# A weight split moved across the seam between head pairs, the bonus in another buffer, and an output copy moved up, in the recurrent stage of a hybrid decoder step

### What is the reference?

```python
def rwkv7_mix(rw, wkv0, ...):                      # W = 1024, 16 heads of 64
    ...
    def step(S, inp):
        r_t, w_t, k_t, v_t, av_t, bv_t = inp
        sa = jnp.einsum('bhvk,bhk->bhv', S, av_t)
        S = S * w_t[:, :, None, :] + sa[..., None] * bv_t[:, :, None, :] + v_t[..., None] * k_t[:, :, None, :]
        return S, jnp.einsum('bhvk,bhk->bhv', S, r_t)
    S, ys = lax.scan(step, wkv0.astype(f32), seq)
    ...
    yn = ((y - mu) * lax.rsqrt(var + GN_EPS)).reshape(B, T, W) * lnx_w.astype(f32) + lnx_b.astype(f32)
    bonus = jnp.sum(r_h * k_h * r_k.astype(f32), axis=-1, keepdims=True) * v_h
    out = (yn + bonus.reshape(B, T, W)) * g
...
a_out, wkv_new = rwkv7_mix(...)
b_out, v_rows = sgu_mix(...)
c_out = mem_xattn(...)
br = jnp.einsum('btnw,nwd->btnd', stack([a_out, b_out, c_out], axis=2), p['w_branch'])
gates = jax.nn.sigmoid(gt.reshape(B, T, N_BRANCH, D_MODEL))
mix = jnp.sum(gates * br, axis=2) @ p['w_out']
```

### What does the change do?

Four things. (1) The low part that closed a pair (`weights_low(5)`) is done in the next pair instead (`weights_low(-1)`, the same unit), behind the evictions of ABt, ABs, beCt and beCs and the addition into `t_rt`, ahead of the copies of A2 and B2. For the first pair the stage ahead leaves it out, and for the stage behind the last pair `branch_dve` does it. (2) ScalarE evicts the bonus sums into `t_ck`, which is free at that time, instead of `bon`, and no longer waits for the previous pair's `gated_out`. (3) VectorE's multiplication that makes the bonus reads `t_ck` and writes `bon`; it stands behind `weights_low(-1)`, ahead of A2's copy, where it stood behind B4's before. (4) The copy of the output `y_` out of bank 6 stands ahead of `prepare_rest` (three operations for the next pair) instead of behind it.

```diff
         def beside_dve(dve):
             def unit(n):
-                lo_unit(dve, U_W + n + 2)
+                if n + 1 < UNITS_W:
+                    lo_unit(dve, U_W + n + 2)
...
                 tt(c5(t_rt), c5(t_ad), bmid(m_id[:, :], NC), ALU.add)
+                weights_low(-1)
+                dve.wait_ge(S("turned_out"), OUT0_A + N_OUT_A * i + OUT_A["bonus"] + 1)
+                tt(bon, t_ck, row_(i + 16), ALU.mult)
                 plain(t_a2, "A2")
                 plain(t_b2, "B2")
...
                 plain(t_bd, "B4")
-                dve.wait_ge(S("turned_out"), OUT0_A + N_OUT_A * i + OUT_A["bonus"] + 1)
-                tt(bon, bon, row_(i + 16), ALU.mult)
                 prepare_norm(dve, vv, i + 1)
...
                 prepare_kk(dve, vv, i + 2)
-                prepare_rest(dve, vv, i + 1)
                 dve.wait_ge(S("y_ps"), i + 1)
                 vv.do(dve.tensor_copy(y_, bank[6][:, 0:T]), "y_out")
+                prepare_rest(dve, vv, i + 1)
                 ps("g")
...
                 tt(row_(i), ym, bon, ALU.add, "gated_out")
-                weights_low(5)
...
                 ps("bonus")
-                act.wait_ge(S("gated_out"), j)
-                aa.do(act.activation(bon, pbank("bonus")[:, 0:T], ACT.Copy), "turned_out")
+                aa.do(act.activation(t_ck, pbank("bonus")[:, 0:T], ACT.Copy), "turned_out")
...
         def branch_dve(dve, vv):
+            lo_unit(dve, U_BR[0] + 1, 6, 8)
             dve.wait_ge(S("bh_ready"), 2)
```

### What did one profiled run look like?

One profiled execution on the slowest core, in us unless ns is written; L12 is line 12 of the kernel. 1 busy time (PEld: TensorE's weight loads), 2 busy tenths in 40 slices (PEclk: granted clock), 3 DMA queues, 4 the chain that ended last, 5 costly groups with the idle time before them and its releaser, 6 DMA issues.

```text
span 2413.5 us, 48839 instructions
## 1 busy us (share of the span) xinstructions
PE 2351.0 (97%) x19616; PEld 2252.7 (93%) x19616; DVE 1473.5 (61%) x2125; ACT 879.6 (36%) x1048; POOL 131.3 (5%) x203
## 2 busy tenths in 40 slices
PE   8999999999999999999999998999999999999999
PEld 6899989898888888888999988999999999999998
DVE  5644544566677666776535457665666666566676
ACT  6443344343332233322434344333333333333334
POOL 3000011000000010000001010000000000000003
PEclk9999999999999999999999999999999999999999
DMA  7554487342333243332445633444444444444443
GB/s 267 185 165 142 160 285 251 97 140 90 99 100 96 85 137 96 100 96 86 151 153 160 197 105 105 157 140 143 158 151 149 147 156 140 143 157 151 152 145 110
DMA packets 282189, 346.67 MB, mean 144 GB/s; under 512 B 6957, under 2 KB 240733, under 8 KB 280907
## 3 DMA queue, kind: packets, MB, share of 16 engines
q1 hardware_dynamic: 271883, 307.66, 39.6%
q0 software_dynamic: 9712, 36.30, 4.5%
q10 hardware_dynamic: 464, 0.79, 0.1%
HBM read 333.83 MB, written 10.89 MB: 143 GB/s over the span
## 4 chain that ended last, share of the span: by engine, by line
PE 82%; DVE 10%; issue 4%; ACT 1%; DMA 1%; DVEq 1%; SPq 0%; ACTq 0%
PE bank L246 19%; PE bank L255 19%; PE bank L247 19%; PE bank L227 4%; PE bank L229 4%; PE bank L228 4%; PE bank L1193 3%; DVE work L911 2%; ACT hi L211 1%; DVE lo L218 1%; PE bank L1210 1%; PE bank L511 1%; DVE work L1025 1%; PE bank L512 1%; PE bank L518 1%
## 5 line engine op out<-in xcount | busy, mean ns | idle before, releaser
L218 DVE TENSOR_TENSOR lo<-raw,hi 128x2048 fp32r<-128x2048 f32 x286 | 655.8, 2293 | 502.9 <-ACT hi L211 485.6
L246 PE MATMUL bank<-ah,hi 128*128 128x320 f32 x3200 | 957.4, 313 | 0.2 <-DVE al L532 0.2
L247 PE MATMUL bank<-al,hi 128*128 128x320 f32 x3200 | 945.9, 309 | 0.0
L211 ACT ACTIVATE hi<-raw 128x2048 fp32r<-128x2048 f32 x286 | 548.0, 1916 | 935.1 <-PE bank L255 681.1
L246 PEld LDWEIGHTS bank<-ah,hi 128*128 128x128 f32 x3200 | 601.0, 188 | 15.4 <-issue 13.3
L247 PEld LDWEIGHTS bank<-al,hi 128*128 128x128 f32 x3200 | 601.4, 188 | 0.4
L255 PE MATMUL bank<-ah,lo 128*128 128x320 f32 x3200 | 545.4, 311 | 2.5 <-DVE lo L218 2.5
L255 PEld LDWEIGHTS bank<-ah,lo 128*128 128x128 f32 x3200 | 486.4, 188 | 7.4 <-DVE lo L218 4.1
L227 PE MATMUL bank<-bh,hi 128*128 128x320 f32 x704 | 218.7, 311 | 0.2 <-DVE work L2410 0.2
L229 PE MATMUL bank<-bh,lo 128*128 128x320 f32 x704 | 217.5, 309 | 0.0
L228 PE MATMUL bank<-bl,hi 128*128 128x320 f32 x704 | 217.5, 309 | 0.0
(11 more groups left out here) (386 smaller groups left out, 2090.7 us busy)
## 6 DMA issues: line engine op xcount, KB each, us to landing
raw<-in_w_in SPq DMA_DIRECT2D x98, 1024.0 KB, 5.3
raw<-in_w_up SPq DMA_DIRECT2D x88, 1024.0 KB, 5.1
raw<-in_w_down SPq DMA_DIRECT2D x44, 1024.0 KB, 5.1
raw<-in_w_branch SPq DMA_DIRECT2D x24, 1024.0 KB, 5.5
raw<-in_w_out SPq DMA_DIRECT2D x16, 1024.0 KB, 5.4
raw<-in_w_mem_k SPq DMA_DIRECT2D x8, 1024.0 KB, 5.8
raw<-in_w_mem_v SPq DMA_DIRECT2D x8, 1024.0 KB, 5.2
work<-in_cache_mem_k POOLq DMA_DIRECT2D x8, 1024.0 KB, 6.0
```

The lines of the kernel that those rows point to most:

```text
L211: act.activation(hi[c % NS][:, :], raw[c % 2][:, :], ACT.Copy).then_inc(S("hi_done"), 1)
L218: dve.tensor_tensor(lo[c % NS][:, :], raw[c % 2][:, :], hi[c % NS][:, :], ALU.subtract)\
L246: pe.matmul(out, w, xh[:, 8 * h + k, :], start=h + k == 0, stop=False)
L247: pe.matmul(out, w, xl[:, 8 * h + k, :], start=False, stop=False)
```

### How fast was the old version?

| | before |
|---|---|
| median of 3 runs | 2416.08 us (2415.68 to 2416.69) |
| the profiled execution's own time | 2415.23 us |
| span of the profile | 2413.5 us |
| mean granted TensorE clock | 0.996 |
| PE busy | 2351.0 us (97%) |
| DVE busy | 1473.5 us (61%) |
| ACT busy | 879.6 us (36%) |
| recurrent stage, 550 to 1150 us: PE, DVE, ACT busy | 576.23, 418.55, 182.82 of 600 us |

### Did it help?

The kernel now needs 1.2% more time.

| | before | after |
|---|---|---|
| median | 2415.98 us | 2444.57 us (2442.04 to 2445.78, 4 runs) |
| ratio | 1 | 1.0117, 95% interval 1.0099 to 1.0134 |
| span of the profile | 2413.5 us | 2444.1 us |
| mean granted TensorE clock | 0.996 | 0.984 |
| PE, DVE, ACT busy | 2351.0, 1473.5, 879.6 us | 2370.3, 1473.6, 879.6 us |

What follows compares the result with a forecast made beforehand. TensorE was taken to bound the recurrent stage, through stalls in its order. Seams +7.7 us, first pair +3.3 and output copy -4.5 made +6.5, of which 6 was kept: 2422.0 us, range 2416 to 2427.

Steps and rivals of the forecast that it cites:

- the place and the kind of the stall: At the seams, TensorE wants the moved split before A2, but score evictions delay it: a 3.7 us stall at each.
- The two waits of 1.3 us a seam: TensorE's waits for ScalarE's ssq eviction and VectorE's A2 copy, 1.3 us each; both were to go, 2.6 us a seam.
- The rival of a shorter stall: Split reaches TensorE sooner at seams: 2.2 us stall, 0.4 us gained each, kernel about 2410 us; faster by over 0.2%: 0.08.
- the gain of the earlier output copy: Once a pair, TensorE's 0.56 us wait for the output copy goes: 8 x 0.56 = -4.5 us.
- the sum: Seams +7.7 us, first pair +3.3, output copy -4.5: +6.5 us, of which 6 was kept for small overlaps.
- what the late split costs at full clock: Seams: 3.7 us stall less 2.6 us of removed waits, +1.1 each, seven times +7.7; first pair +3.3 us.
- The other half of the idea: At seams, the bonus eviction no longer waits for the previous pair's gated output, removing TensorE's 1.3 us ssq wait.

### Why was the prediction wrong?

The forecast was 2422.0 us, 6 us more than before, within 2416 to 2427; measured were 2444.6 us. The main cause of the 28.6 us is the weight split in its new place: TensorE, the engine that bounds the stage, stands idle 3.5 us in the first pair and 4.3 us at each of the seven seams, and its granted clock is halved behind each of these waits. Moving the split alone, and nothing else, took the kernel from 2416.3 to 2441.1 us. Putting surplus matmuls into that wait, with the split exactly as late, kept the clock full and took 15.4 us off.

1. Right: the place and the kind of the stall. It was read from the rows before that TensorE asks for the split ahead of the products A2 while VectorE is still copying earlier products out of TensorE's banks (the evictions), and the longest wait after is this one. The two waits of 1.3 us a seam are gone, as forecast. The rival of a shorter stall (2.2 us a seam) did not come.
2. Right: the gain of the earlier output copy, forecast at 4.5 us. With this part alone the kernel took 2410.6 us, 5.3 us less than before (2.9 to 7.7 by the interval); the traces show 0.57 us a pair.
3. Wrong, and the step that failed: the sum took every matmul behind the stall at the duration it had before. It had a term for idle time and none for the clock. The trace after shows the granted clock at half for the 6 us behind each wait (0.51 from 1031 to 1037 us), with 38 small products in 2.29 us where 40 took 1.38. With surplus matmuls in the wait a seam took 17.85 us and not 19.88, so the half clock costs 2.03 us a seam; in the first pair 19.06 against 16.84, 2.2 us. Together 7 x 2.03 + 2.2 = 16.4 us, more than half of the loss. The Trainium skill, in "TensorE: Matmul & The Clock Gate", section "What's actually happening", says that "the default state is throttled, and activity releases the throttle"; these traces agree, with 0.51 behind the idle stretch and 1.00 where surplus matmuls fill it.
4. Mis-sized: what the late split costs at full clock. Forecast at +1.1 us a seam and +3.3 us in the first pair, it measured 17.85 - 16.01 = +1.84 us and 16.84 - 13.15 = +3.7 us, together 16.6 us where 11.0 were summed. This alone breaks the range: with the wait filled and the clock full the kernel still took 2429.2 us. The wait itself was 4.34 us and not 3.7. The forecast let the evictions start where the split had stood, 0.19 us behind VectorE's last operation of the pair; they start 0.54 us behind it, and from the last addition to the split it takes 0.23 us more. The 0.54 us are probably the return to the top of VectorE's loop, which ran unseen beside the split when that closed the pair. This is an inference. The profile names TensorE's products as what VectorE waited for, but with the split moved alone these were ready 0.23 us before VectorE's last operation ended, and the 0.54 us were the same.
5. The ledger: 16.6 for lateness, 16.4 for the clock, less 8 x 0.57 for the copy, makes 28.4 us; the medians differ by 28.6. The profiled spans differ by 30.6 us, 1.3 of it ahead of the recurrent stage. There the change only leaves one split out, and two other kernels with the same omission reached the stage at 549.5 and 550.2 us, against 549.7 before and 551.0 after, so I take the 1.3 us for scatter between runs.
6. The other half of the idea, ScalarE's earlier bonus eviction, earned nothing: with the split back at the end of the pair the kernel took 2430.4 us. The 1.3 us wait it removed came back one step later, as 1.25 us for VectorE's evictions, and the bonus multiplication ahead of A2's copy made the next wait 2.05 us. With surplus matmuls in that wait and the full clock back it took 2418.1 us, so 12.3 us were again the half clock. What is left is still 7.5 us more than with the output copy moved alone; about 0.7 us a seam of it are the longer waits.

The parts don't add up singly (the split alone +24.7 us, the others alone +14.0, together +28.6). The clock falls at most once a seam in each of these kernels, which would explain it: both sets of waits bring the same fall. What stays open is why equal waits sometimes bring it and sometimes not. With the split two eviction groups earlier, a wait of 2.2 us was followed by the half clock at three seams of seven, and with the split moved alone the fall was missing at one seam of seven.

### What carries over to other kernels?

When TensorE bounds a stage, price a new wait twice: its own length less the waits it replaces, and the matmuls behind it at half clock, here 2.0 us on top of 1.8. Compare the longest single wait of before and after, not only the sum, and read the granted clock in stretches of a few us around it. Look also at what a moved piece of work had covered: VectorE's 2.29 us split at the end of the loop body had left no gap ahead of the evictions, and without it there were 0.54 us, probably the loop's return.

### What did the runs show of the hardware?

The granted clock fell behind waits well below 4.3 us. One of 2.23 us was enough at three seams of seven, and there the clock fell over a microsecond after the wait had ended. One of 2.05 us with another of 1.25 us 3.6 us earlier had the half clock behind it (40 products in 1.55 us), while two of 1.3 us, 6.3 us apart, had not (0.92 us). During one such fall the transfers moved 3 GB/s, and beside 178 GB/s the clock stayed full where TensorE was kept busy. Surplus matmuls, counted as pure loss, made a kernel 15.4 us faster in one case and 12.3 us in the other.
